# Ten blocks of the next layer's conditioning read in one feed-forward stage instead of two stages

## The chip, the cores and the metric

The kernel runs on one core of a Trainium2 chip. The metric is the time of one launch on the device, in microseconds (us). Before the change three runs took 2421.77, 2423.09 and 2429.4 us; the median is 2423.09.

The engines are named as in the profile: PE is TensorE (matmuls), PEld its weight loads, DVE is VectorE, ACT is ScalarE, SP is SyncE, whose queue issues the weight transfers. All ACT transfers go through ScalarE's own queue.

## The reference

Two layers of a hybrid decoder act on 256 prompt rows and 8 sample rows with the same weights. The conditioning `c` (9 rows: one for the prompt, eight for the samples) goes through one product per layer, and its 9216 columns are the shifts, scales and gates of the layer's three parts:

```python
mod = (jax.nn.silu(c) @ w_ada + b_ada).reshape(B, N_SUB, 3, D_MODEL)
m_shift, m_scale, m_gate = mod[:, :, 0], mod[:, :, 1], mod[:, :, 2]
def sub_in(t, i):
    return rmsnorm(t, norm_pre[i]) * (1.0 + m_scale[:, i, None]) + m_shift[:, i, None]
def sub_out(t, y, i, res):
    return t + res * m_gate[:, i, None] * rmsnorm(y, norm_post[i])
x = sub_out(x, swiglu(sub_in(x, 0), ffn_up[0], ffn_down[0]), 0, FFN_RES)
...
merged = (g_a * ya.astype(x.dtype) + g_b * yb.astype(x.dtype)) @ w_out
x = sub_out(x, merged, 1, 1.0)
x = sub_out(x, swiglu(sub_in(x, 2), ffn_up[1], ffn_down[1]), 2, FFN_RES)
```

`ya` is a RWKV-7 time mixing and `yb` a gated DeltaNet, both fed by one projection `h @ w_in`. All data are 32-bit floats. Nothing of what is computed differs between the two kernels; the product `silu(c) @ w_ada` of the second layer needs only `c`, so it can be done at any time before that layer begins.

## The kernel before

**Stages.** Each layer is a feed-forward part (first FFN), a mixing part, the chunked gated delta rule and the output projection, and a second FFN. An FFN has an up half of 22 turns (two weight tiles of 1024 x 128 a turn, gate and value) and a down half of 8 turns (three tiles a turn). The mixing part has 76 turns of one `w_in` tile each. Between its dense matmuls stand small steps of the two mixers, placed by turn numbers: from turn 5 on, every three turns one pair of RWKV heads is prepared (`prep`), where TensorE sums squares, waits for ScalarE and VectorE, and multiplies again.

**Weights.** Every weight tile of 512 KB goes through a ring of five slots. ScalarE casts it to a high part (L716), VectorE subtracts that part from it (L724), two tiles ahead of TensorE, and TensorE makes three products per k (`linear`). TensorE's matmul helper is L853, so nearly all its rows have that line. `weight_plan` writes down the order in which TensorE uses the tiles, `ring_slots` gives each the slot that was free longest, and SP issues the loads in that order, each after the last use of its slot. In the mixing part one slot holds adaLN tiles only, and the other four hold `w_in` tiles.

**adaLN.** The conditioning product is cut into 18 blocks of 512 columns a layer. A block is five pieces: four unit pieces, each with its own 512 KB tile of `w_ada` (four matmuls on four column groups into bank 7), and a sum piece that adds the groups up. Around the sum ScalarE copies twice: the four groups' rows out of bank 7 (L1363, after the fourth unit), and the block's sums into `modv` (L1367, after the sum). TensorE waits for the first copy before a sum and for the second before the next block's first unit. ScalarE makes these copies at the start of its next turn, behind the casts and the activation of the turn it is in.

How many pieces a turn has is told by `ffn_pieces` and `mix_pieces`. Before the change layer 0 does 4 blocks ahead of everything, 6 in its first FFN, 15 in its mixing part (its own last eight, then seven of layer 1, 75 pieces on 75 turns) and 3 of layer 1 in its second FFN (15 pieces on the first 15 up turns). Layer 1 does its own last eight blocks in its mixing part, 40 pieces: one on each even turn and one on turns 1 and 3. Its FFNs have none.

The second FFN of either layer also carries work on the sampled DeltaNet states in its up half: states of 512 KB come and go on ScalarE's queue, and on odd turns TensorE adds an outer product. In layer 0 the next layer's parameters are loaded in turn 2 as well.

After the down half TensorE sums the squares of the eight output tiles in bank 7 (`mean_square_tiles`), for which it waits until all blocks due so far are in `modv`.

Of the kernel before, what the change touches and what calls it, by code (L numbers as in the profile page):

```python
# [21 lines left out]
NT = D // P  # L22
# [15 lines left out]
FT = D_FF // P  # L38
# [9 lines left out]
ADA_N = 512  # L48
ADA_BLOCKS = 9 * D // ADA_N
ADA_UNITS = 4  # L50
ADA_FIRST, ADA_FFN, ADA_MIX, ADA_LATE = 4, 10, 18, 3
UNITS = 16
HALVES = (slice(0, 64), slice(64, 128))
LN_EXP, SILU_TANH, SIGMOID = "natural_log_exp_and_others", "silu_and_others", "sigmoid_and_others"
# [47 lines left out]

def ffn_pieces(l, i_ffn, turn):

    if l or turn >= (FT + 6, ADA_LATE * (ADA_UNITS + 1))[i_ffn]:
        return 0
    return 2 if i_ffn == 0 and turn in (1, 3) else 1


def ffn_units(l, i_ffn, turn):  # L110

    first = sum(ffn_pieces(l, i_ffn, t) for t in range(turn))
    return sum(n % (ADA_UNITS + 1) < ADA_UNITS for n in range(first, first + ffn_pieces(l, i_ffn, turn)))
# [13 lines left out]

def mix_pieces(l, turn):

    if l == 0:  # L130
        return 1 if turn < 75 else 0
    return 1 if turn % 2 == 0 or turn in (1, 3) else 0


def weight_plan():

    plan = ada_units(0, 0, ADA_FIRST)
    in_mixing = set()
    for l in range(DEPTH):
        units = ada_units(0, ADA_FIRST, ADA_FFN) if l == 0 else []  # L140
        for t in range(FT):
            plan += [(l, "up0", 2 * t), (l, "up0", 2 * t + 1)]
            n = ffn_units(l, 0, t)
            plan, units = plan + units[:n], units[n:]
        for o in range(NT):
            plan += [(l, "down0", 3 * o + n) for n in range(3)]
            n = ffn_units(l, 0, FT + o)
            plan, units = plan + units[:n], units[n:]
        assert not units
        units = ada_units(l, ADA_FFN, ADA_MIX)  # L150
        if l + 1 < DEPTH:
            units += ada_units(l + 1, 0, ADA_FFN)
        first, piece = len(plan), 0
        for t in range(TURNS):
            plan.append((l, *TILES[t]))
            for _ in range(mix_pieces(l, t)):
                if piece % (ADA_UNITS + 1) < ADA_UNITS:
                    plan.append(units.pop(0))
                piece += 1
        assert piece % (ADA_UNITS + 1) == 0  # L160
        in_mixing |= set(range(first, len(plan)))
        plan += [(l, "out", n) for n in range(NT)]
        for t in range(FT):
            plan += [(l, "up1", 2 * t), (l, "up1", 2 * t + 1)]
            n = ffn_units(l, 1, t)
            plan, units = plan + units[:n], units[n:]
        assert not units
        plan += [(l, "down1", n) for n in range(3 * NT)]
    return plan, in_mixing


# [20 lines left out]
def build(nc, I, O):  # L192
    ctx = ExitStack()
    with ctx:
# [493 lines left out]
        plan, in_mixing = weight_plan()  # L688
# [11 lines left out]
        def done(key):  # L700

            return lin_done.nth(where[key] + 1)
# [28 lines left out]
        with nc.Block() as block:  # L731
# [116 lines left out]
            for l in range(DEPTH):  # L848

                @block.tensor  # L850
                def _(pe):
# [38 lines left out]
                    def ada_pieces(n):  # L890
                        for _ in range(n):
                            ada_piece()
# [25 lines left out]
                    def ffn(i_ffn):  # L918
                        pe.wait_ge(h_ready.sem, h_ready.next(pe))
                        for t in range(FT):  # L920
# [7 lines left out]
                            if i_ffn == 1 and t % 2 and t // 2 < H_B:  # L928
                                n = t // 2
# [13 lines left out]
                        for o in range(NT):  # L943
                            if o >= 4:
                                pe.wait_ge(out_taken.sem, out_taken.at(base + o - 3))
                            for n, (k0, kt) in enumerate(DOWN):
                                linear(banks[o % 4][:, 0:T], (f"down{i_ffn}", 3 * o + n), hid_hi[:, k0:k0 + kt],
                                       hid_lo[:, k0:k0 + kt], n == 0, n == 2)
                            if i_ffn == 0:
                                ada_pieces(ffn_pieces(l, 0, FT + o))  # L950
                        if l == 0:
                            pe.wait_ge(ada_taken.sem, ada_taken.nth((ADA_FFN, ADA_MIX + ADA_FFN)[i_ffn]))
                        mean_square_tiles(h)
# [377 lines left out]
                def _(act):  # L1331
# [39 lines left out]
                    def ada_pieces(n):  # L1371
                        for _ in range(n):
                            ada_piece()
# [18 lines left out]
                    def ffn(i_ffn):  # L1392
# [13 lines left out]
                            if i_ffn == 1 and l + 1 < DEPTH and t == 2:  # L1406
                                load_parameters(l + 1)
                        for o in range(NT):
                            if i_ffn == 0:
                                ada_pieces(ffn_pieces(l, 0, FT + o - 1))  # L1410
                            for n in range(3):
                                ahead(act, high, (l, f"down{i_ffn}", 3 * o + n))
                            act.wait_ge(lin_done.sem, done((l, f"down{i_ffn}", 3 * o + 2)))
                            act.copy(y[:, o, :], banks[o % 4][:, 0:T]).then_inc(out_taken.sem, out_taken.one())
                            act.wait_ge(out_taken.sem, out_taken.all())
                            act.activation(h[:, o, :], y[:, o, :], ACT.Square).then_inc(sq_ready.sem, sq_ready.one())
                            act.wait_ge(sq_ready.sem, sq_ready.all())
                        if i_ffn == 1:
                            for n in gk_out:
                                act.wait_ge(n.sem, n.all())  # L1420
                            act.wait_ge(samp_out.sem, samp_out.all())
# [962 lines left out]
```

## Time and profile before

| what | us |
|---|---|
| median of three runs | 2423.09 |
| lowest and highest | 2421.77, 2429.4 |
| the profiled execution's own time | 2427.5 |
| its span in the trace | 2425.8 |
| TensorE matmul busy | 2116.3 (87%) |
| VectorE busy | 1284.9 (53%) |
| ScalarE busy | 916.3 (38%) |

The span is the time between the first and last instruction of the trace, and the profiled execution's own time lies 1.7 us above it. Busy shares are averages over stages that have different limits. The chain that ended last runs through TensorE for 73% of the span, through VectorE for 11%, ScalarE for 5% and transfers for 4%. The mean granted clock of TensorE over the span is 0.899 of full speed. The transfers moved 353.40 MB, 146 GB/s over the span.

### The profile page before, as it was taken

To read this page: it belongs to the slowest core of one execution; us is meant where nothing else is said; L and a number is where in the kernel's file an instruction comes from. 1 tells how busy PE (TensorE), PEld (TensorE's weight loads), DVE (VectorE), ACT (ScalarE), POOL (GpSimd) and SP (SyncE) were. 2 spreads that over 40 slices of the span, in tenths; PEclk is the share of its full clock that TensorE was granted. 3 is DMA by queue.
4 is the path that set the end of the run, shared out by engine and by line. 5 is a ranking of instruction groups with operands and counts; after the bars stand their busy time and mean duration, and the time that the engine had idled before them with its cause. 6 is when DMAs were issued, how large, how long until landed. Compare 5 with 4: busy or idle time off the path is not lost.

```text
span 2425.8 us, 45678 instructions
## 1 busy us (share of the span) xinstructions
PE 2116.3 (87%) x19580; PEld 1892.2 (78%) x19580; DVE 1284.9 (53%) x2159; ACT 916.3 (38%) x1706; POOL 4.8 (0%) x30
## 2 busy tenths in 40 slices
PE   4999688979998996699969996998798989769997
PEld 3889677879777775588969995888797787558897
DVE  3454445644465425577556644455545644447863
ACT  2343343434474204233434443433345640142343
POOL 0000000000000000000000000000000000000000
PEclk7999899989998777899989997888799987679998
DMA  6877455555555414388626653434444443235873
GB/s 220 230 217 206 133 157 161 154 130 142 149 142 142 114 44 124 108 245 231 194 87 180 181 176 99 127 106 117 92 116 131 110 114 96 61 96 170 229 200 97
DMA packets 593720, 353.40 MB, mean 146 GB/s; under 512 B 57140, under 2 KB 554326, under 8 KB 591966
## 3 DMA queue, kind: packets, MB, share of 16 engines
q1 hardware_dynamic: 489344, 302.23, 43.6%
q10 hardware_dynamic: 104174, 48.25, 8.3%
q8 instruction: 155, 2.54, 0.4%
q14 instruction: 47, 0.39, 0.1%
HBM read 332.27 MB, written 18.50 MB: 145 GB/s over the span
## 4 chain that ended last, share of the span: by engine, by line
PE 73%; DVE 11%; ACT 5%; DMA 4%; ACTq 4%; issue 3%; SPq 0%; DVEq 0%
PE bank L853 69%; DMA ring<-in_w_ada 2%; ACTq L618 2%; DVE ring_r L724 1%; PE bank L637 1%; DMA ring<-in_ffn_up 1%; DVE far L1824 1%; ACT w_hi_r L716 1%; DVE big L1824 1%; DVE h L1824 1%; DVE h_r L1824 1%; DVE y L1824 1%; DVE xT L1827 1%; PE bank L650 1%; DMA far<-t_blocks 1%
## 5 line engine op out<-in xcount | busy, mean ns | idle before, releaser
L853 PE MATMUL bank<-big_r,w_hi_r 128*128 128x264 f32 x4160 | 1086.7, 296 | 89.0 <-DVE h_r L1824 75.1
L853 PE MATMUL bank<-big_r,ring_r 128*128 128x264 f32 (+1 forms) x3456 | 1002.7, 290 | 0.0
L853 PEld LDWEIGHTS bank<-big_r,w_hi_r 128*128 128x128 f32 x4160 | 758.8, 194 | 162.8 <-DVE h_r L1824 78.8
L853 PE MATMUL bank<-h_r,w_hi_r 128*128 128x264 f32 x2752 | 805.4, 293 | 0.0
L724 DVE TENSOR_TENSOR ring_r<-ring,w_hi_r 128x1024 fp32r<-128x1024 f32 (+2 forms) x440 | 524.3, 1195 | 474.4 <-ACT w_hi_r L716 470.9
L853 PEld LDWEIGHTS bank<-big_r,ring_r 128*128 128x128 f32 (+1 forms) x3456 | 672.0, 194 | 1.0
L716 ACT CAST w_hi_r<-ring 128x1024 fp32r<-128x1024 f32 (+2 forms) x440 | 451.4, 1026 | 544.9 <-PE bank L853 330.3
L853 PEld LDWEIGHTS bank<-h_r,w_hi_r 128*128 128x128 f32 x2752 | 539.6, 196 | 1.1
L853 PE MATMUL bank<-big,far 64*64 64x64 f32 (+2 forms) x1440 | 161.6, 269 | 0.0
L853 PEld LDWEIGHTS bank<-big,far 64*64 64x64 f32 (+1 forms) x1440 | 126.8, 145 | 7.8 <-issue 7.3
L1824 DVE TENSOR_TENSOR big<-big,bank 128x264 f32<-128x264 f32 (+3 forms) x144 | 66.4, 467 | 106.5 <-PE bank L853 95.1
L853 PE MATMUL bank<-ring,c 128*32 128x256 f32 x1152 | 95.9, 413 | 26.2 <-DMA ring<-in_w_ada 20.5
L853 PE MATMUL bank<-big 128*64 128x64 f32 (+4 forms) x704 | 94.3, 290 | 16.0 <-DVE big L1824 14.4
L853 PEld LDWEIGHTS bank<-big 128*64 128x64 f32 (+2 forms) x704 | 64.9, 170 | 39.5 <-DVE big L1824 19.4
L853 PE MATMUL bank<-far 64*64 64x64 f32 (+2 forms) x928 | 88.8, 255 | 1.1 <-ACT far L1477 1.1
L853 PE MATMUL bank<-h,mean_all 128*128 128x264 f32 x160 | 47.4, 461 | 46.8 <-ACT h L1383 46.8
L853 PEld LDWEIGHTS bank<-h,mean_all 128*128 128x128 f32 x160 | 36.3, 233 | 56.8 <-ACT h L1383 49.3
L853 PE MATMUL bank<-far,big 64*64 64x64 f32 x704 | 78.9, 248 | 0.0
L853 PEld LDWEIGHTS bank<-far 64*64 64x64 f32 (+2 forms) x928 | 64.6, 145 | 15.7 <-issue 12.7
L1827 DVE SCALAR_TENSOR_TENSOR rs<-big,pcol,rs 128x256 f32<-128x256 f32 x78 | 37.8, 485 | 60.1 <-ACT rs L1522 57.9
L853 PEld LDWEIGHTS bank<-far,big 64*64 64x64 f32 x704 | 59.8, 150 | 11.6
L853 PEld LDWEIGHTS bank<-ring,c 128*32 128x32 f32 x1152 | 24.4, 111 | 51.6 <-DMA ring<-in_w_ada 27.4
(290 smaller groups left out, 1966.1 us busy)
## 6 DMA issues: line engine op xcount, KB each, us to landing
ring<-in_ffn_up SPq DMA_DIRECT2D x176, 512.0 KB, 4.2
ring<-in_w_in SPq DMA_DIRECT2D x148, 512.0 KB, 3.8
ring<-in_w_ada SPq DMA_DIRECT2D x144, 512.0 KB, 4.0
ring<-in_ffn_down SPq DMA_DIRECT2D x64, 512.0 KB, 3.7
far<-in_state_gdn_ssm ACTq DMA_DIRECT2D x28, 512.0 KB, 5.5
ring<-in_ffn_down SPq DMA_DIRECT2D x32, 384.0 KB, 3.1
ring<-in_w_out SPq DMA_DIRECT2D x16, 512.0 KB, 3.8
out_sample_gdn_ssm<-far ACTq DMA_DIRECT2D x16, 512.0 KB, 4.7
```

The source lines that it names most:

```text
L618: act.dma_start(into[rows, :, cols], t_blocks[n, part_of, :, :].rearrange("u s t -> s u t")).then_inc(block_out.sem, block_out.one())
L637: i = pe.matmul(banks[2][hf, u * 32:(u + 1) * 32].rearrange("p (a t) -> p a t", t=1 << n), lt[hf, u, :], unit_cols(t_b[hf, u, :], n, 0), s ...
L650: i = pe.matmul(banks[3][hf, u * 32:(u + 1) * 32].rearrange("p (a t) -> p a t", t=1 << n), x_b[hf, u, :], unit_cols(tt_b[hf, u, :], n, 1), ...
L716: act.copy(w_hi[:, m % HI, 0:size], ring[:, slot[n], 0:size]).then_inc(hi_ready.sem, hi_ready.one())
L724: dve.tensor_tensor(ring_r[:, slot[n], 0:size], w, w_hi[:, m % HI, 0:size].bitcast(F32), ALU.subtract).then_inc(lo_ready.sem, lo_ready.one())
L853: return pe.matmul(out, lhsT, rhs, start=start, stop=stop)
L1824: return dve.tensor_tensor(out, a, b, op)
L1827: return dve.scalar_tensor_tensor(out, a, s, b, op0, op1)
```

## The change

The seven blocks of layer 1 that layer 0 did in its mixing part move to layer 0's second FFN, which now does ten. `mix_pieces` no longer distinguishes layers, so layer 0's mixing part has 40 pieces (its own eight blocks), on the same turns as layer 1's. `ffn_pieces` gives the second FFN of layer 0 two pieces on each of the first 20 up turns, one on each of the last two, and one on each of the eight down turns: 50 pieces. The plan of weights, TensorE's and ScalarE's loops over the down half follow, with one more call at the end of ScalarE's.

```diff
-ADA_FIRST, ADA_FFN, ADA_MIX, ADA_LATE = 4, 10, 18, 3
+ADA_FIRST, ADA_FFN, ADA_MIX, ADA_LATE = 4, 10, 18, 10
...
-    if l or turn >= (FT + 6, ADA_LATE * (ADA_UNITS + 1))[i_ffn]:
+    if l or (i_ffn == 0 and turn >= FT + 6):
         return 0
-    return 2 if i_ffn == 0 and turn in (1, 3) else 1
+    return 2 if turn in (1, 3) or (i_ffn and turn < 20) else 1
...
 def mix_pieces(l, turn):
 
-    if l == 0:
-        return 1 if turn < 75 else 0
     return 1 if turn % 2 == 0 or turn in (1, 3) else 0
...
+        for o in range(NT):
+            plan += [(l, "down1", 3 * o + n) for n in range(3)]
+            n = ffn_units(l, 1, FT + o)
+            plan, units = plan + units[:n], units[n:]
         assert not units
-        plan += [(l, "down1", n) for n in range(3 * NT)]
...
-                            if i_ffn == 0:
-                                ada_pieces(ffn_pieces(l, 0, FT + o))
+                            ada_pieces(ffn_pieces(l, i_ffn, FT + o))
                         if l == 0:
                             pe.wait_ge(ada_taken.sem, ada_taken.nth((ADA_FFN, ADA_MIX + ADA_FFN)[i_ffn]))
                         mean_square_tiles(h)
...
-                            if i_ffn == 0:
-                                ada_pieces(ffn_pieces(l, 0, FT + o - 1))
+                            ada_pieces(ffn_pieces(l, i_ffn, FT + o - 1))
...
                             act.wait_ge(sq_ready.sem, sq_ready.all())
+                        ada_pieces(ffn_pieces(l, i_ffn, FT + NT - 1))
```

On SP's queue, at the start of layer 0's mixing part, `in_w_in` being the projection's tiles and `in_w_ada` the adaLN tiles. Before:

```order
L837 DMA ring<-in_w_in 128x8x128
L837 DMA ring<-in_w_ada 128x2x512
L837 DMA ring<-in_w_in 128x8x128
L837 DMA ring<-in_w_ada 128x2x512
L837 DMA ring<-in_w_in 128x8x128 x2
L837 DMA ring<-in_w_ada 128x2x512
```

The same place now:

```order
L838 DMA ring<-in_w_in 128x8x128
L838 DMA ring<-in_w_ada 128x2x512
L838 DMA ring<-in_w_in 128x8x128 x3
L838 DMA ring<-in_w_ada 128x2x512
L838 DMA ring<-in_w_in 128x8x128 x2
L838 DMA ring<-in_w_ada 128x2x512
```

Behind the fifth turn an adaLN tile comes with every second or fourth `w_in` tile instead of with every one or two.

On SP's queue, from the output projection (`in_w_out`) into layer 0's second FFN (`in_ffn_up`). Before:

```order
L837 DMA ring<-in_w_out 128x8x128 x7
L837 DMA ring<-in_ffn_up 128x8x128 x2
L837 DMA ring<-in_w_ada 128x2x512
L837 DMA ring<-in_ffn_up 128x8x128 x2
L837 DMA ring<-in_w_ada 128x2x512
```

The same place now:

```order
L838 DMA ring<-in_w_out 128x8x128 x8
L838 DMA ring<-in_ffn_up 128x8x128 x2
L838 DMA ring<-in_w_ada 128x2x512 x2
L838 DMA ring<-in_ffn_up 128x8x128 x2
L838 DMA ring<-in_w_ada 128x2x512 x2
```

Each pair of up tiles is now followed by two adaLN tiles (by one where one of the two pieces is a sum), on twenty turns instead of twelve of fifteen with one.

On ScalarE, the last turn of the down half of layer 0's second FFN: casts of weight tiles, the output's copy to `y` and its square. Before:

```order
L716 CAST w_hi_r<-ring 128x1024 x2
L1414 COPY y<-bank 128x264
L1416 ACTIVATE h<-y 128x264
L1422 ACT_TABLE_LOAD
L1377 ACTIVATE rs<-bank,epsc 128x264
```

The same place now, with the turn's first copy:

```order
L1363 COPY ada_rows<-bank 128x256
L717 CAST w_hi_r<-ring 128x768
L717 CAST w_hi_r<-ring 128x1024 x2
L1413 COPY y<-bank 128x264
L1415 ACTIVATE h<-y 128x264
L1367 COPY modv<-bank 128x36
L1422 ACT_TABLE_LOAD
L1377 ACTIVATE rs<-bank,epsc 128x264
```

The tenth block's copy of its sums to `modv` now stands behind the last output's square, and TensorE's mean square behind that copy.

## Rows read from the trace of the kernel before

**Rows 1.** Stages by windows: from:to, length, busy by engine, PEclk, DMA share, GB/s.

```profile
53.40:206.00 152.60, 147.03 (x1232) 136.10 (x1232) 77.98 (x111) 54.89 (x75) 0.00 (x0) 0.99 0.75 216
206.00:280.50 74.50, 73.44 (x584) 70.35 (x584) 28.01 (x27) 31.94 (x45) 0.00 (x0) 0.98 0.70 199
...
304.70:820.00 515.30, 469.86 (x5510) 410.75 (x5510) 266.97 (x566) 237.06 (x545) 0.00 (x0) 0.94 0.55 149
...
1000.50:1169.90 169.40, 162.88 (x1208) 145.69 (x1208) 120.42 (x145) 53.87 (x72) 0.00 (x0) 0.96 0.80 224
1169.90:1238.75 68.85, 67.77 (x544) 66.90 (x544) 29.29 (x34) 31.31 (x42) 0.00 (x0) 1.00 0.65 188
...
1489.00:2011.50 522.50, 467.06 (x5258) 420.94 (x5258) 265.95 (x562) 232.51 (x531) 0.00 (x0) 0.89 0.44 118
...
2188.70:2337.70 149.00, 147.62 (x1088) 136.34 (x1088) 120.71 (x144) 52.26 (x66) 0.00 (x0) 0.98 0.72 207
```

In the order of these rows: layer 0's first FFN, up and down half; its mixing part; its second FFN, up and down half; layer 1's mixing part; layer 1's second FFN, up half.

**Rows 2.** TensorE's waits in layer 0's mixing part: us, times, longest.

```profile
PE bank L853 <- DMA ring<-in_w_ada: 11.1, 11, 1.8
...
PE bank L853 <- DVE big L1824: 5.5, 7, 2.0
PE bank L853 <- ACT modv L1367: 3.1, 2, 2.0
PE bank L853 <- ACT ada_rows L1363: 2.8, 1, 2.8
```

**Rows 3.** TensorE's waits in layer 1's mixing part.

```profile
PE bank L853 <- DVE big L1824: 19.4, 11, 4.5
```

**Rows 4.** Windows from early mixing to the first inversion: layer 0, then layer 1.

```profile
314.70:503.40 188.70, 165.88 (x1640) 144.95 (x1640) 99.26 (x199) 81.90 (x197) 0.00 (x0) 0.98 0.57 158
1499.00:1702.90 203.90, 177.61 (x1550) 160.71 (x1550) 98.95 (x199) 80.68 (x191) 0.00 (x0) 0.86 0.44 121
```

**Rows 5.** Timeline, TensorE, layer 0: start, us, instruction, idle before and its releaser.

```profile
339.60 0.70 PE L853 MATMUL bank<-far,ones_half 128*128 128x256 f32 x2
...
349.49 0.70 PE L853 MATMUL bank<-far,ones_half 128*128 128x256 f32 x2 [1.10 <-DVE big L1824]
```

**Rows 6.** Timeline, TensorE, layer 1, the same two matmuls.

```profile
1526.77 0.70 PE L853 MATMUL bank<-far,ones_half 128*128 128x256 f32 x2
...
1536.67 0.70 PE L853 MATMUL bank<-far,ones_half 128*128 128x256 f32 x2 [2.61 <-DVE big L1824]
```

**Rows 7.** Timeline, TensorE, layer 0's second FFN: a unit piece and a sum.

```profile
1008.74 0.64 PE L853 MATMUL bank<-ring,c 128*32 128x256 f32 x8
...
1042.41 0.52 PE L853 MATMUL bank<-sel,ada_rows 128*128 128x18 f32 x4
```

**Rows 8.** Window: the turns of that up half that have pieces.

```profile
1008.70:1122.30 113.60, 110.01 (x805) 94.58 (x805) 77.69 (x95) 34.79 (x47) 0.00 (x0) 0.95 0.90 252
```

**Rows 9.** TensorE's wait for a block's copy in layer 0's first FFN.

```profile
PE bank L853 <- ACT modv L1367: 0.9, 1, 0.9
```

**Rows 10.** TensorE's wait for subtracted tiles in layer 0's second FFN.

```profile
PE bank L853 <- DVE ring_r L724: 5.1, 4, 2.0
```

**Rows 11.** Timeline, end of that FFN: mean square on TensorE, last square on ScalarE.

```profile
1233.95 3.72 PE L853 MATMUL bank<-h,mean_all 128*128 128x264 f32 x16
...
1234.56 0.42 ACT L1416 ACTIVATE h<-y 128x264 f32<-128x264 f32 x1
```

**Rows 12.** Transfers, 1010 to 1120 us: count, KB each, median us from issue to landing.

```profile
ring<-in_ffn_up SPq DMA_DIRECT2D x28, 512.0 KB, 5.7
```

**Rows 13.** The page's groups: cast and subtraction; busy, mean ns, idle before.

```profile
L724 DVE TENSOR_TENSOR ring_r<-ring,w_hi_r 128x1024 fp32r<-128x1024 f32 (+2 forms) x440 | 524.3, 1195 | 474.4 <-ACT w_hi_r L716 470.9
...
L716 ACT CAST w_hi_r<-ring 128x1024 fp32r<-128x1024 f32 (+2 forms) x440 | 451.4, 1026 | 544.9 <-PE bank L853 330.3
```

## The prediction

> **What bounds the kernel now.** I read the table of stages first, because one average over the span hides two kinds of stage [rows 1]. In the feed-forward stages TensorE is busy nearly throughout (162.88 of 169.40 us in the first half of layer 0's second FFN): each us of TensorE work put there is paid. The mixing part is another matter: 469.86 of 515.30 us are busy in layer 0, and the busy time itself stretches when the clock falls. So the question is what seven blocks cost where TensorE is full, and what their absence gives back where it is not.
>
> The second thing to see is that the trace already holds the mixing part as it will be. Layer 1 runs 40 pieces there, on the turns on which layer 0 will run them after the change. Layer 0 runs 75 pieces in 515.30 us at a mean granted clock of 0.94, layer 1 runs 40 in 522.50 us at 0.89 [rows 1]. Fewer pieces, longer stage.
>
> The waits say why. In layer 0 TensorE waits 11.1 us for adaLN tiles, 3.1 and 2.8 us for the copies of a block's sums: 17.0 us that belong to the pieces [rows 2]. For VectorE's head preparation it waits 5.5 us there, but 19.4 us in layer 1 [rows 2, 3]. The same stretch, from the fourth or fifth turn to the first inversion, takes 188.70 us at clock 0.98 in layer 0 and 203.90 us at 0.86 in layer 1 [rows 4]. In the timeline the first two norm matmuls of the preparation (the rows with ones_half) stand 9.89 us apart in layer 0 and 9.90 us in layer 1 [rows 5, 6], although a piece more lies between them in layer 0: the period belongs to ScalarE and VectorE, and a piece only fills TensorE's wait. In layer 0 the wait before the second is 1.10 us, in layer 1 it is 2.61 us, and what follows it in layer 1 runs at the lower of the two clock levels (1.2 GHz instead of 2.4).
>
> **The change part by part.** The sum goes against the profiled execution's own 2427.5 us (span 2425.8 and 1.7 around it), 4.4 us above the median 2423.09 of runs between 2421.77 and 2429.4. A block is four unit pieces, each with a 512 KB tile, and one sum piece. The mixing part loses 28 units and 7 sums. The second FFN had 15 pieces (12 units, 3 sums) in its up half. It gets 42 there (34 units, 8 sums) and 8 (6 units, 2 sums) in its down half.
>
> *Mixing part.* Layer 0 becomes what layer 1 is: 522.50 - 515.30 = +7.2 us [rows 1]. It is made of +15.2 in the preparation [rows 4] and about -8 in the rest. Ends: -8, if the clock does not fall in the preparation and only the rest's gain stays; +15, if the clock falls and the rest gives nothing. I take +7.2.
>
> *Up half of the second FFN.* A unit is 0.64 us on TensorE, a sum 0.52 [rows 7]. So 22 units and 5 sums are 16.7 us, on an engine with nothing to hide them: 186.1 us is the lower end. But the tiles must also arrive. The half moves 224 GB/s x 169.40 us = 37.9 MB [rows 1], and 22 tiles of 0.524 MB make it 49.5. In the stretch that now holds the adaLN tiles beside the sampled states the DMA engines are busy at 0.90 and move 252 GB/s [rows 8], so this stretch has a tenth in hand, not a half. After the change twenty turns hold all but the last four up tiles and two adaLN tiles (3.1 MB): 46.3 MB at 252 GB/s are 184 us, and two turns at the 6.9 us of the first FFN (152.60 / 22) add 14: 198 us. Then the hand-overs: with two pieces a turn, eight times a sum stands in one turn with the piece before or after it, and TensorE then waits for ScalarE, whose copies stand behind its next two casts. The one such place before, in the first FFN, cost 0.9 us [rows 9]. Eight are 7 us, of which I count 4, since part falls where TensorE would wait for a tile anyway. That makes 202 us: +32.6. The price per piece that this half pays now leads to the same place: against layer 1's same half (149.00 us with no pieces) the 15 cost 20.4 us, 1.36 each, parameter loads included, and 27 more at that price are +37. The upper end is in rival C.
>
> What is queued behind these waits: the loads stand in one SP queue and each waits for the tile five places earlier, so a late piece on TensorE also delays the issue of the next turn's up tiles. Behind ScalarE's copies stand the casts of the next up tiles, behind these VectorE's subtractions, and TensorE waits for the latter (5.1 us now [rows 10]).
>
> *Down half.* Six units and two sums: 4.9 us by the piece. The first FFN's down half, with six pieces, takes 74.50 against 68.85 us [rows 1], 0.94 each, so eight are 7.5. I take +6. The tiles hide under the down matmuls there.
>
> *End of the FFN.* TensorE now must see the last block's copy before it may write bank 7 for the mean square. That copy stands on ScalarE behind the last output's copy and square. Before, TensorE began at 1233.95, and ScalarE's square ran from 1234.56 for 0.42 us, to 1234.98 [rows 11]: 1.0 us of delay at least, plus a small copy. I take 1.4, ends 1.0 and 2.5. All 16 mean-square records shift with it.
>
> *Nothing else.* The count of all matmuls, casts, copies and bytes stays. Layer 1 still reads its first ten blocks long after they are written, and its own stages keep their order.
>
> Sum: 7.2 + 32.6 + 6 + 1.4 = +47 us: 2474.7 by the profiled execution, 2470 by the median.
>
> **The rivals.**
> A is the forecast: up half limited by the transfers at the rate seen now. 2470, own range 2458 to 2482, chance 0.58.
>
> B, the transfers have room. If 252 GB/s is only what was asked for, the pieces cost TensorE's own time: 16.7 + 4.9 + 1.0 + 7.2 = +30, 2453; with the mixing part at -8 instead, 2438. For it speaks that TensorE waited for late tiles only 5.1 us in this stage [rows 10]. Against it the share of 0.90, and that a tile of up weights already takes 5.7 us to land [rows 12]. The Trainium skill (DMA: Bandwidth & Descriptors, Specifications) gives about 358 GB/s as the HBM limit of a core and full line rate from 512 bytes on; by that figure 49.5 MB would take an estimated 138 us and never bind, which is this case. The trace agrees only in part: 252 GB/s at share 0.90 points to a ceiling near 280. Chance 0.17.
>
> C, the ring of five slots turns into a chain. With four tiles a turn the first up tile of a turn is issued only when the turn before the last one ends. It must land (5.7 us now [rows 12], 7.8 with one tile more of 2.1 us ahead of it), be cast (1.03) and subtracted (1.20) [rows 13]: 10.0 us a turn. Twenty turns and the last two make 214 us, +45; with all hand-overs exposed +52. With the rest +60 to +67: 2483 to 2490, and 2498 if the mixing part takes its upper end. For it speaks that any longer wait of TensorE also lowers its clock (0.95 in this stretch now [rows 8]); against it, that landing times include queueing, which is partly counted twice. Chance 0.16.
>
> D, faster: the mixing part gives everything back. Its 17.0 us of waits for pieces [rows 2] and the pieces' own 21.6 us on TensorE (28 x 0.64 + 7 x 0.52) go, 38.6 in all, against 16.7 + 4.9 + 1.0 = 22.6 in the FFN: -16, 2407. It decides as soon as the mixing part ends under 515.3 - 22.6 = 492.7 us. Against it stands layer 1, which has this very schedule and takes 522.50. Chance 0.05.
>
> E, no change: the mixing part gives back 16 to 30 of the 38.6 and the FFN pays only TensorE's price. Chance 0.04.
>
> **How the numbers follow.** A measurement here can tell about 0.3% (7.3 us) from no change. D alone is faster, 0.05. E alone is within, 0.04. A, B and C are slower, 0.91. The range runs from the low end of B, 2438, to the high end of C with a margin for the mixing part's own uncertainty, 2503.
>
> **What would show it.** Right: layer 0's mixing part at 515 to 530 us with a clock near 0.89, and longer waits for VectorE in the preparation. The up half near 202 us with a DMA share near 0.9 over its first twenty turns, and waits for the subtraction (late up tiles) of some 15 us or more where 5.1 stood. The down half near 75, and mean-square matmuls that begin 1 to 2 us after the last down matmul. An up half at 186 with few waits would be B; over 212 with TensorE's clock well under 0.95, C. A mixing part under 500 us would make the main reading of layer 1 wrong.

## The result and the profile after

The changed kernel took 2483.47 us (median of four runs, 2478.11 to 2491.06). The kernel before took 2422.43 (four runs, 2418.89 to 2429.4). The ratio is 1.0251, with a 95% interval of 1.0213 to 1.0288: slower by 61 us. A second series of five runs of the changed kernel, later, gave 1.0217 (1.0193 to 1.0241). The medians of the two series lie 5 us apart and the ratios 8 us, so differences of that size between runs of different series are not read here.

The profiled execution of the changed kernel took 2478.11 us, span 2476.4, mean granted clock 0.887. That is 50.6 us more span than before. The table sets the stages beside each other; a stage ends where VectorE starts to scale the output `y`.

| stage | before | after | difference |
|---|---|---|---|
| up to the end of layer 0's first FFN | 280.52 | 276.31 | -4.2 |
| layer 0: mixing, delta rule, output projection | 695.32 | 699.23 | +3.9 |
| layer 0: second FFN | 262.91 | 317.71 | +54.8 |
| layer 1: first FFN | 225.82 | 225.34 | -0.5 |
| layer 1: mixing, delta rule, output projection | 699.76 | 697.01 | -2.8 |
| layer 1: second FFN | 242.23 | 241.58 | -0.7 |

The first row and the last three are stages that the change does not touch, and their differences, 8.2 us shorter in all, are what one execution differs from another. The two stages that it touches are 58.7 us longer, and all that is clear of such differences stands in layer 0's second FFN.

The windows of the changed kernel (from:to, length, busy time of TensorE, its weight loads, VectorE, ScalarE and GpSimd, granted clock, DMA share, GB/s), in this order: layer 0's mixing part; its preparation up to the first inversion; the second FFN's up half and down half; and the turns of that up half with two pieces:

```profile
300.50:819.80 519.30, 466.61 (x5258) 420.38 (x5258) 266.81 (x566) 232.46 (x531) 0.00 (x0) 0.89 0.45 119
310.50:510.70 200.20, 175.00 (x1548) 158.48 (x1548) 98.95 (x199) 79.77 (x191) 0.00 (x0) 0.88 0.45 123
1000.00:1216.10 216.10, 191.07 (x1403) 165.06 (x1403) 120.48 (x144) 56.74 (x82) 0.00 (x0) 0.88 0.77 225
1216.10:1293.25 77.15, 75.21 (x600) 70.88 (x600) 29.32 (x33) 32.08 (x46) 0.00 (x0) 0.98 0.76 219
1008.70:1200.00 191.30, 168.14 (x1241) 143.62 (x1232) 109.26 (x131) 51.06 (x75) 0.00 (x0) 0.88 0.81 238
```

Against [rows 1] the mixing part grew from 515.30 to 519.30 us, and against [rows 4] its preparation from 188.70 to 200.20. The up half grew from 169.40 to 216.10 us, +46.7. Read it as TensorE's time and the gaps in it. Idle time rose from 6.5 to 25.0 us, +18.5. Busy time rose from 162.88 to 191.07, +28.2; the 27 pieces account for 16.7 of that at the durations of [rows 7], and the other 11.5 is slower work: the granted clock fell from 0.96 to 0.88. The down half grew by 8.3. The DMA share fell below the 0.90 of [rows 8], and so did the rate, to 238 GB/s.

TensorE's waits in the second FFN of the changed kernel (us, times, longest):

```profile
PE bank L854 <- ACT modv L1367: 13.1, 5, 7.6
...
PE bank L854 <- ACT ada_rows L1363: 7.5, 4, 3.6
PE bank L854 <- DVE ring_r L725: 3.3, 2, 1.9
```

TensorE waits 20.6 us, in nine places (eight of them, 19.8 us, in the up half), for the two small copies that ScalarE makes around a block's sum; the one such place of the first FFN before cost 0.9 us [rows 9]. For late tiles, which come to it through VectorE's subtraction, it waits less than before [rows 10]: 3.3 us.

The longest of the nine, in the timeline of TensorE and ScalarE (start, us, instruction, idle time before and its releaser; ACTq is ScalarE issuing a transfer):

```profile
1022.90 1.05 ACT L717 CAST w_hi_r<-ring 128x1024 fp32r<-128x1024 f32 x1 [0.84 <-DMA ring<-in_ffn_up]
...
1023.86 0.39 ACT L1402 ACTIVATE big<-bank 128x264 f32<-128x264 f32 x1
...
1024.27 0.39 ACTq L1772 DMA_DIRECT2D out_sample_gdn_ssm<-far  x1
...
1024.69 0.57 ACTq L1333 DMA_DIRECT2D far<-in_b_ada  x1
...
1025.56 0.51 PE L854 MATMUL bank<-sel,ada_rows 128*128 128x18 f32 x4
...
1032.39 0.72 ACTq L1356 DMA_DIRECT2D out_sample_gdn_conv<-in_state_gdn_conv  x1
1033.46 0.19 ACT L1367 COPY modv<-bank 128x36 f32<-128x36 f32 x1 [9.22 <-issue]
1033.70 1.08 PE L854 MATMUL bank<-ring,c 128*32 128x256 f32 x8 [7.63 <-ACT modv L1367]
```

The sum ends at 1026.07. The next block's first unit is the second piece of the same turn, and it needs the copy to `modv`. ScalarE is then in the middle of turn 2, where it issues the next layer's parameter loads one after the other. The copy takes 0.19 us and comes 7.4 us late. The unit itself then takes 1.08 us instead of 0.64, and dense matmuls behind it begin 0.22 us apart instead of 0.12, as they do at the lower clock level: the long wait also costs the clock.

Of the other seven waits in the up half, five (10.1 us) stand behind a late up tile. The chain of work of the changed kernel shows one (start, us, what):

```profile
1091.87 7.91 DMA ring<-in_ffn_up
...
1099.80 0.02 ACT w_hi_r L717
...
1100.75 0.39 ACT big L1402
...
1101.58 0.38 ACT ada_rows L1363
...
1102.01 19.75 PE bank L854 x136
```

The load starts when TensorE is done with the ring slot. ScalarE casts the tile once it has landed, then makes its activation and the copy, and TensorE waits for the copy. The chain passes through seven such up tiles in this half, each 4.7 to 8.2 us from issue to landing; in the kernel before, it passes through two there.

In the mixing part the waits became those of layer 1. TensorE in layer 0's mixing part, changed kernel:

```profile
PE bank L854 <- DVE big L1824: 19.4, 11, 4.5
...
PE bank L854 <- DMA ring<-in_w_ada: 3.6, 2, 2.0
```

The first line answers to 5.5 us in [rows 2] and equals [rows 3] to the digit; the second answers to 11.1 us.

### The profile page after: what moved, and what is told of

Its sections match the earlier page's. It is cut to its first block, busy times and chain, and to the rows that moved or that the text cites. A ratio compares the mean times of both kernels' runs of the same rounds, so it can differ in the third digit from the quotient of the medians.

```text
span 2476.4 us, 45688 instructions
## 1 busy us (share of the span) xinstructions
PE 2142.5 (87%) x19580; PEld 1918.4 (77%) x19580; DVE 1285.0 (52%) x2159; ACT 915.4 (37%) x1706; POOL 4.8 (0%) x30
## 4 chain that ended last, share of the span: by engine, by line
PE 72%; DVE 12%; ACT 5%; DMA 5%; ACTq 3%; issue 3%; SPq 0%; DVEq 0%
PE bank L854 68%; DMA ring<-in_ffn_up 2%; ACTq L619 2%; DVE far L1824 1%; PE bank L638 1%; DVE ring_r L725 1%; ACT w_hi_r L717 1%; DVE big L1824 1%; DMA ring<-in_w_ada 1%; DVE h L1824 1%; DVE h_r L1824 1%; DVE y L1824 1%; DVE xT L1827 1%; PE bank L651 1%; DVE h L1875 1%
## 5 line engine op out<-in xcount | busy, mean ns | idle before, releaser
L854 PE MATMUL bank<-big,far 64*64 64x64 f32 (+2 forms) x1440 | 170.8, 276 | 0.0
L638 PE MATMUL bank<-far 64*64 64x32 f32 x768 | 33.4, 253 | 40.5 <-DMA far<-t_blocks 40.5
```

The lines of the kernel that those rows point to most:

```text
L638: i = pe.matmul(banks[2][hf, u * 32:(u + 1) * 32].rearrange("p (a t) -> p a t", t=1 << n), lt[hf, u, :], unit_cols(t_b[hf, u, :], n, 0), s ...
L854: return pe.matmul(out, lhsT, rhs, start=start, stop=stop)
```

## The experiments

Two theories stood after the result. By the first, the loss above TensorE's own price is the hand-overs: with two pieces a turn a sum falls into the turn of its neighbours, and the copy is queued on ScalarE behind casts and transfers. By the second, it is the bytes: tiles come too late. A third question was whether the mixing part gives anything back, and a fourth what the preparation's slower clock costs. Each quoted expectation carries its theories with it; a number in one holds for that text alone. Where one reckons with 204.1 us for the changed kernel's preparation, that window ran 3.9 us past the first inversion, which the trace puts at 510.7; 200.20 is the right figure.

### Pieces in the rhythm two, two, one

Five pieces on every three turns, so that a block is spread over three turns and the sum stands alone in the third, with a turn's end between each copy and its use. Same tiles, same bytes, 50 pieces in all; 37 of them fall into the up half and 13 into the down half, instead of 42 and 8.

```diff
-    return 2 if turn in (1, 3) or (i_ffn and turn < 20) else 1
+    if i_ffn:
+        return 1 if turn % 3 == 2 else 2
+    return 2 if turn in (1, 3) else 1
```

> Layer 0's second FFN has its 50 pieces in the rhythm two, two, one, so that a sum always stands alone in its turn and the next block's first unit in the turn after it. The bytes are the same, 37 pieces fall into the up half (42 in the changed kernel) and 13 into the down half. Theory 1 (hand-overs): the 20.6 us that TensorE waits there for ScalarE's two copies (13.1 and 7.5) go to under 3 us, little takes their place, and the time falls by 15 to 22 us against the changed kernel, to about 2465. Theory 2 (transfers): the copies were late only because the up tiles are late; the waits move to the subtracted tiles (3.3 us now, then 12 or more) and the time falls by 0 to 6 us.

Measured: 2458.97 us (2450.12 to 2464.34), ratio 1.0152 (1.0122 to 1.0181). The window over the whole second FFN of this run, and TensorE's waits in it:

```profile
1001.60:1273.42 271.82, 255.11 (x2003) 227.55 (x2003) 149.53 (x178) 88.58 (x128) 0.00 (x0) 0.95 0.81 241
```

```profile
PE bank L856 <- DVE ring_r L727: 10.0, 10, 2.3
...
PE bank L856 <- ACT modv L1369: 2.3, 2, 1.5
```

The stage takes 271.8 us where the changed kernel took 293.25. The waits for the copies fall from 20.6 to 2.3 us, and a part of them, 6.7 us, returns as waits for late tiles (3.3 to 10.0). The clock rises from 0.90 over the stage to 0.95. So the places of the pieces alone were worth some 20 us (21.4 against this profile of the changed kernel, 17.6 against that of the second series, whose stage took 289.4), with no byte fewer.

### The same pieces with small tiles

Each unit of these blocks loads 64 columns of a weight row in place of 512, and TensorE multiplies these 64 four times over, so its work is the same and an eighth of the bytes moves. The other 448 columns are left out, so layer 1's conditioning lacks them.

```diff
+                        cols = 64 if m and t // ADA_UNITS < ADA_FFN else ADA_N
...
+                            if ada[b][0] and ada[b][1] < ADA_FFN:
+                                out = out.rearrange("p (a t) -> p a t", a=4)
+                                rhs = ring[:, slot[n], 64 * (g % 2):64 * (g % 2) + 64].unsqueeze(1).to_broadcast([P, 4, 64])
```

> The changed kernel, with each adaLN tile of layer 0's second FFN cut to 64 KB (64 of its 512 columns are loaded, and TensorE multiplies these four times over, so its work is the same; layer 1's conditioning is left wrong by that). 18.4 MB fewer are moved there. Theory 1 (hand-overs): the order of ScalarE's copies is as before; the wait behind the parameter loads (7.6 us) stays, the others shrink to below 1 us each, time falls by some 8 to 14 us. Theory 2 (transfers): the up half falls from 216 to 180 to 186 us, TensorE's own price, and the time by 30 us or more.

Measured: 2459.71 us (2456.21 to 2466.0), ratio 1.0161 (1.0138 to 1.0185). The same window and waits of this run:

```profile
1002.40:1277.51 275.11, 258.29 (x2003) 227.14 (x2003) 149.59 (x177) 88.87 (x128) 0.00 (x0) 0.94 0.62 175
```

```profile
PE bank L855 <- ACT modv L1371: 11.1, 5, 7.0
...
PE bank L855 <- ACT ada_rows L1367: 2.8, 4, 1.2
```

No wait for late tiles is left, and the waits for the copies shrink to 13.9 us although the order of the pieces is the same. So the bytes count as well, by a way that the waits alone would not have told: a copy stands behind casts, and a cast waits for its tile. In the changed kernel the cast at 1099.80 starts after 2.14 us of idle time that a late up tile ended, and the copy to `ada_rows` behind it comes at 1101.58, for which TensorE waited 3.59 us. The run changes the bytes and not the order in which the five slots come free: with small tiles the chain still passes through five up tiles in the up half, 3.7 to 7.2 us each. So what the hand-overs cost in this run holds the late issue of the up tiles as well; no run changed the ring to tell the two apart.

### Both together

> The rhythm two, two, one and the 64 KB tiles together (the same part of the conditioning is left wrong). The floor of this FFN with ten blocks: TensorE's own price, 28 units of 0.64 us and 7 sums of 0.52 us over the kernel before plus 1 to 2 us at its end. Both theories: second FFN at 258 to 264 us from first matmul to the end of its mean square (238 before, 293 changed), 30 to 35 us under the changed kernel. If the gains of the two edits apart add up to this one, they are two prices; if each alone reaches most of it, they are one price seen twice.

Measured: 2447.12 us (2441.44 to 2449.74), ratio 1.0099 (1.0074 to 1.0123).

```profile
995.50:1259.14 263.64, 253.68 (x2003) 226.79 (x2003) 149.32 (x177) 88.45 (x128) 0.00 (x0) 0.95 0.65 183
```

The stage's window settles the sum. It took 238.25 us before. With both edits it takes 263.64, +25.4, and of these +23.0 are busy time (253.68 against 230.66): TensorE's own price of seven blocks, 22.6 us in the prediction. With only the bytes added (the two-two-one run) it is +33.6; with only the hand-overs added (small tiles) +36.9; with both, the changed kernel, +55.0. So the pieces cost 25.4, the bytes alone 8.2, the hand-overs alone 11.5, and 9.9 us more come only where both meet. The second series' profile has 289.4 in place of 293.25 for this stage, so each of these is good to some 4 us at best.

### The mixing part alone

Forty pieces in layer 0's mixing part, as changed, and three blocks in its second FFN, as before. The seven blocks that the change moves are left out.

```diff
-ADA_FIRST, ADA_FFN, ADA_MIX, ADA_LATE = 4, 10, 18, 10
+ADA_FIRST, ADA_FFN, ADA_MIX, ADA_LATE = 4, 10, 18, 3
...
-    return 2 if turn in (1, 3) or (i_ffn and turn < 20) else 1
+    return 2 if i_ffn == 0 and turn in (1, 3) else 1
```

> The mixing half of the change alone: layer 0's mixing part has 40 pieces as in the changed kernel, the second FFN keeps three blocks in 15 pieces as before, and the other seven blocks of layer 1 are left out. 28 units and 7 sums less work than either kernel. My theory (TensorE only waits there, and at a lower clock): mixing part 3 to 8 us longer than before, time 2423 to 2431, no faster than the kernel before. Rival (the mixing part pays for its pieces): 15 to 38 us faster than the kernel before, 2385 to 2408.

Measured: 2428.81 us over ten runs (2418.49 to 2439.12), ratio 1.0022 (0.9999 to 1.0045): between nothing and +11 us, best value +5. Its mixing part in the profile:

```profile
304.10:820.00 515.90, 462.13 (x5259) 416.60 (x5259) 266.80 (x566) 232.44 (x531) 0.00 (x0) 0.90 0.44 120
```

Thirty-five pieces fewer, 21.6 us by [rows 7], and the part is no shorter than the 515.30 of [rows 1]: TensorE's busy time falls by 7.7 us only (469.86 to 462.13), since the clock falls from 0.94 to 0.90, and its idle time grows by 8.3. This kills the rival by which the mixing part pays for the move.

The runs of this study give more such parts, one profile each. With 75 pieces in layer 0 (the kernel before, and the two runs below that fill layer 1 of it) the window takes 514.9 to 518.3 us, with 40 pieces (seven runs without filler there) 515.7 to 520.2. The means are 516.2 and 517.8.

### The parameter loads one turn later

The 7.63-us wait belongs to one place, so the loads were moved from turn 2 to turn 3.

```diff
-                            if i_ffn == 1 and l + 1 < DEPTH and t == 2:
+                            if i_ffn == 1 and l + 1 < DEPTH and t == 3:
```

> The changed kernel with the loads of layer 1's parameters, 18 issues on ScalarE's queue, in turn 3 of the second FFN's up half instead of turn 2. In turn 2 a sum and the next block's first unit stand together, and TensorE waited 7.6 us for the copy that stood behind these issues; in turn 3 two units stand together and need no copy. Theory 1 (a hand-over costs what stands ahead of the copy on ScalarE): TensorE's wait for that copy goes from 13.1 us over five places to 5 to 7 us, and the time falls by 5 to 8 us against the changed kernel. Theory 2 (the transfers set the pace, the wait only shows it): the same time is waited later for subtracted tiles, and the time stays within 2 us.

Measured: 2471.54 us (2462.4 to 2487.98), ratio 1.0202 (1.017 to 1.0233), against 1.0217 (1.0193 to 1.0241) for the unchanged order in the second series. TensorE's waits in the second FFN of this run:

```profile
PE bank L854 <- ACT ada_rows L1363: 11.8, 4, 5.4
...
PE bank L854 <- ACT modv L1367: 9.3, 5, 4.1
...
PE bank L854 <- DVE ring_r L725: 2.7, 3, 1.4
```

The longest wait is gone, yet the copies' waits together are 21.1 us where they were 20.6 (this profile is of the longest of the six executions, 2487.98 us): the loads now hold up a copy to `ada_rows` instead. A gain of a few us can't be told from none. With both copies in the way of two pieces a turn, moving one obstacle moves the wait. Changing the rhythm of the pieces, above, did help.

### The changed kernel again

> The changed kernel once more, so that the small differences of the other experiments have it beside them on one chip. Both theories: 2475 to 2490 us; second FFN of layer 0 at 285 to 295 us, waits for ScalarE's copies near 20 us there. By the spread of the runs so far (13 us between lowest and highest) differences under 8 us between kernels of two calls say nothing.

Measured: 2478.36 us (2468.31 to 2481.8), ratio 1.0217. The waits for the copies in its second FFN are 12.5 and 6.9 us, 19.4 in all, and the stage's shape is the same.

### Filling the turns without a piece

In the changed kernel's layer 0, four matmuls of 212 columns into a free part of bank 7 on each odd turn of the preparation that has no piece; the same in layer 1 of the kernel before. They add work and no information, and test whether pieces were worth their time as something for TensorE to do.

```diff
+                        if l == 0 and t < PREP0 + 3 * NT and not mix_pieces(l, t):
...
+                            for g in range(4):
+                                mm(banks[7][32 * g:32 * g + 32, 300:512], c32[:, g, :], c32[:, :, :].rearrange("p j r -> p (j r)")[:, 0:212],
```

> The changed kernel; on the 12 odd turns from 5 to 27 of layer 0's mixing part, where the removed pieces stood, TensorE does four matmuls of 212 columns into unused columns of bank 7, on data that is there already: no tile, no copy, nothing reads them. Theory 1 (the clock): the stretch to the first inversion, 204.1 us at granted clock 0.87 in the changed kernel, goes back to 188 to 193 us at 0.95 or more, and the time falls by 8 to 15 us against the changed kernel. Rival (only VectorE's period counts, the clock is a symptom): the stretch stays at 200 to 208 us, and the time stays or rises by up to 7 us (12 fills of 0.55 us).

> The kernel before, with the same fill on the same odd turns of layer 1's mixing part, which never had pieces there. Theory 1 (the clock): layer 1's stretch to the first inversion, 203.9 us at clock 0.86, falls to 188 to 193 us, the whole kernel is 8 to 15 us faster than the kernel before (2406 to 2414), and beats both. Rival: no faster than the kernel before, at most 7 us slower.

Measured: 2474.93 us (2461.74 to 2479.64), ratio 1.0221 (1.019 to 1.0252), for the first, and 2415.68 (2407.15 to 2428.85), ratio 0.9989 (0.9968 to 1.001), for the second. The preparation of the first, in the profile:

```profile
311.70:509.20 197.50, 176.42 (x1645) 154.17 (x1645) 99.13 (x198) 79.75 (x191) 0.00 (x0) 0.92 0.45 125
```

The stretch is 2.7 us shorter than in the changed kernel, with more matmuls in it and the clock at 0.92 instead of 0.88. The medians show no gain in either kernel. Filler on a turn without a piece shortens the waits for VectorE only a little (from 2.60 to 1.92 us and from 4.46 to 4.13 in the changed kernel); that led to the next pair.

### Filling the wait itself

Twelve such matmuls directly ahead of the step that waits for VectorE in each of the eight preparations: in layer 1 of the kernel before, and in both layers of the changed kernel.

```diff
+                        if l == 1 and t - PREP0 in range(3, 3 * NT + 1, 3):
...
+                            for g in range(12):
+                                mm(banks[7][32 * (g % 4):32 * (g % 4) + 32, 300:512], c32[:, g % 4, :],
+                                   c32[:, :, :].rearrange("p j r -> p (j r)")[:, 0:212], free, free)
```

> The kernel before, with twelve matmuls of 212 columns (some 1.6 us, on data that is there, read by nothing) ahead of each of the eight product steps of layer 1's head preparation, where TensorE waits 15.8 us in eight waits for VectorE. Theory 1 (TensorE's idle time there lets its clock fall, and the matmuls behind it run at half rate): no dense turn at half rate is left, clock 0.97 or more, the stretch to the first inversion falls from 203.9 to 188 to 194 us, and the kernel is 8 to 14 us faster than before. Rival (the fall has another cause, such as the light work of the product steps themselves): half-rate turns stay, the stretch stays at 200 us or more, and the time is within 5 us of before or above it.

> The changed kernel with the same twelve matmuls at the same eight places in both layers' mixing parts. Theory 1: both stretches at 188 to 194 us, 18 to 28 us faster than the changed kernel beside it. Rival: both at 200 us or more, within 8 us of the changed kernel. If one layer's stretch falls and the other's does not, chance in where the clock falls is larger than the effect.

Measured for the kernel before with filler: 2417.01 us over twelve runs (2410.17 to 2424.03), ratio 0.9975 (0.9959 to 0.999). From the first matmul of layer 1's mixing part to the first inversion, kernel before:

```profile
1489.00:1702.90 213.90, 186.47 (x1606) 168.79 (x1606) 102.37 (x203) 82.71 (x196) 0.00 (x0) 0.86 0.44 120
```

and with the filler:

```profile
1489.90:1692.30 202.40, 185.00 (x1796) 163.93 (x1796) 102.45 (x203) 82.73 (x196) 0.00 (x0) 0.92 0.46 127
```

The trace has 190 more matmul records there (two for each filler matmul), and yet TensorE's busy time is a little less, because the clock is 0.92 instead of 0.86. One execution's stretch is not the next one's: without filler layer 1 took 206.2 to 219.6 us over nine profiles of this study. With filler it took 202.40 here and 202.20 in the other run.

The chain of waits tells how. Dense turns of one tile, in layer 1 of the kernel before (start, us, engine, line, count):

```profile
1536.67 15.76 PE bank L853 x100
...
1615.24 16.31 PE bank L853 x100
...
1658.39 9.56 PE bank L853 x100
```

A hundred matmuls take 9.56 us at the upper clock level and 15.8 to 16.3 where the clock has fallen. The slow turn at 1536.67 follows a wait of 2.61 us [rows 6], the one at 1615.24 the longest wait of [rows 3], 4.5 us. The length of a wait does not settle it alone: a wait of 2.79 us in the same stretch was followed by a fast turn, and one of 2.82 in the changed kernel's layer 0. In the sixteen stretches without filler and with 40 pieces, one profile each, the wait of 4.5 to 5.2 us was followed by slow matmuls every time, that of 2.6 us in fifteen, that of 2.8 us in ten, and the waits under 1 us never. In the run with the filler these slow turns remain:

```profile
1608.55 14.23 PE bank L853 x100
1632.61 13.64 PE bank L853 x92
```

The gain was expected at 8 to 14 us and is 0.25%, about 6 us (2 to 10 by the interval). It is the one version here that is faster than both kernels. Theory 1 came out in part: in the expectation's window, which begins 10 us later, the stretch fell from 203.9 to 192.4 us, and the slow turn at 1536.67 is gone. But two slow turns are left, which it had said would go. So idle time is part of the cause; that something else, such as the rival's light work of the product steps, has a part in it is not excluded.

For the changed kernel with filler in both layers: 2465.32 us (2463.17 to 2475.44), ratio 1.0184 (1.0159 to 1.021). That is 13 us less by the medians than the second series without filler (1.0193 to 1.0241), 8 by the ratios, and the two intervals still overlap; 18 to 28 had been expected, though both stretches fell into the range expected for them (189.6 and 192.2 us in that window). In layer 0, where 40 pieces without filler gave 207.1 to 211.1 us from the first matmul to the first inversion (seven profiles), this run has 199.6. With 75 pieces it had been 197.9 to 198.7 (three profiles). So filler does for the preparation most of what the pieces had done: it stands in a wait, and the clock stays higher.

One slow turn remains in layer 0 and two in layer 1 (100 matmuls in 15.73 us and 92 in 13.66). Layer 0's, in the chain first and then its first matmul in the timeline:

```profile
421.95 16.89 PE bank L854 x100
```

```profile
421.95 1.22 PE L854 MATMUL bank<-far,ones_half 128*128 128x256 f32 x2 [3.26 <-DVE big L1832]
```

This is the turn of the longest wait, 4.46 us in the changed kernel. Twelve matmuls left 3.26 us of it, and the turn stayed slow. The next wait, 1.60 us in both layers, was followed by 92 matmuls in 9.00 us in layer 0 and by the 13.66 in layer 1. Whether more filler there would help was not tried.

The Trainium skill says of the clock that "the default state is throttled, and activity releases the throttle" (TensorE: Matmul & The Clock Gate, Part 1: The HAM clock gate). These runs agree with it where the filler raised the clock of the stretch from 0.86 to 0.92; the turns behind what was left of the waits stayed slow.

## Why the prediction was right, and where it failed

The time came out in the range, 13 us above the 2470 forecast, and on the slower side as foreseen. That the forecast was this near is partly luck. The first median lies just outside the forecast's own range of 2458 to 2482, and the second series' inside it. The profiled execution is 50.6 us longer, near the +47, because the stages that the change does not touch were 8.2 us shorter in it; the others grew by 58.7. And of the two stages, one was taken too high and one too low.

*Mixing part, +7.2.* By the profile +3.9 up to the end of the output projection, +5 (0 to +11) for the edit alone: inside the ends given, and by the means of the profiles only +1.6. One pair of profiles was a thin base: layer 1's own preparation, from which the +15.2 came, varied from 206.2 to 219.6 us. The template was right in kind: the preparation takes 200.20 us at clock 0.88, where layer 1 took 203.90 at 0.86 [rows 4], with the same 19.4 us of waits. It is +11.5 instead of +15.2. Two slow turns grew by about as much, in the changed kernel's chain:

```profile
344.98 15.77 PE bank L854 x100
...
423.54 16.15 PE bank L854 x100
```

Before, the turns at 349.49 and 427.09 took 9.58 and 9.57 us each: 12.8 us. The rest of the part gave back 7.5 where about 8 was said.

*Up half, +32.6: the steps that failed.* It measured +46.7. The sum had three parts above the old time: TensorE's price 16.7, transfers 12, hand-overs 4. The hand-overs were mis-sized. They were priced from the one place in the first FFN that the trace showed, 0.9 us [rows 9], eight times, and half of that was taken as hidden. Eight of them measured 19.8 us, up to 7.6 at one place. What the price left out was what ScalarE does in that particular turn: casts that themselves wait for tiles, state transfers, and in turn 2 the parameter loads. The prediction named this queue (copies behind the next casts) but took the duration from a stage with fewer bytes, and it did not follow the late tile through ScalarE's cast to the copy, where five of the eight waits came from.

A second part was missing: 11.5 us of slower clock behind these waits. In its place stood 12 us for transfers as waits for tiles, "some 15 us or more" for the subtraction. That wait went down to 3.3: ScalarE's late copies stopped TensorE first, and where the two-two-one rhythm took these away, it was 10.0 again. Nor did the transfers run at the rate seen before, as the forecast had it: the turns with two pieces moved 238 GB/s at a share of 0.81, under the 252 at 0.90 of [rows 8]. So the term of 12 was wrong in form. The bytes were real: alone they cost 8.2 us, and 9.9 more through the hand-overs. By parts the half is 169.4 + 16.7 + 11.5 of slower work + 18.5 of idle time = 216.1.

*Down half and tail, +7.4.* Measured +8.3. The tail went as worked out, as the changed kernel's timeline shows:

```profile
1287.04 0.52 PE L854 MATMUL bank<-sel,ada_rows 128*128 128x18 f32 x4
...
1287.65 0.42 ACT L1415 ACTIVATE h<-y 128x264 f32<-128x264 f32 x1
1288.11 0.19 ACT L1367 COPY modv<-bank 128x36 f32<-128x36 f32 x1
...
1288.35 3.83 PE L854 MATMUL bank<-h,mean_all 128*128 128x264 f32 x16 [0.79 <-ACT modv L1367]
```

The sum starts at 1287.04 behind the last down matmul, and the mean square 1.31 us later, behind the square and the copy; 1.4 was taken. The sum's own 0.52 us is part of that and also of the down half's price, so the copy itself cost 0.79. In [rows 11] it began before the square.

*The rivals.* B, transfers with room, falls: small tiles made the changed kernel faster, and with the two-two-one rhythm they still take 8.2 us off the stage. TensorE's own price is nearly what the run with both edits pays. But the ceiling near 280 that the text on B reads from share and rate is not there: over 6 us of the turns with pieces the kernel before moved 335 GB/s, and the changed kernel 358:

```profile
1060.00:1066.00 6.00, 6.00 (x45) 4.60 (x44) 3.42 (x2) 1.98 (x2) 0.00 (x0) 1.00 1.08 335
```

```profile
1096.00:1102.00 6.00, 2.42 (x24) 1.80 (x22) 3.81 (x3) 2.76 (x4) 0.00 (x0) 1.00 1.09 358
```

The Trainium skill's 358 GB/s for a core (DMA: Bandwidth & Descriptors, Specifications) was touched in that short stretch, and far from reached on average: 238 GB/s in the turns with two pieces, 241 over the stage of the two-two-one run. It was no guide to the time, since late tiles cost time at average rates well below it. C forecast 2483 to 2490, where the first median lies, and its sign, an up half over 212 us with the clock well under 0.95, was met: 216.10 at 0.88. Its mechanism happened in part. The chain does pass through up tiles that were issued when TensorE freed a slot, seven times where it was twice. But it does so in seven of 22 turns and not in each, and mostly through ScalarE's copies: for the subtraction that C named, TensorE waited 3.3 us. Nor did the median landing time of the up tiles grow as C reckoned; it stayed at 5.8 us against 5.7 [rows 12]:

```profile
ring<-in_ffn_up SPq DMA_DIRECT2D x37, 512.0 KB, 5.8
```

Its remark that a longer wait lowers the clock held behind the long waits and not behind each. D and E fall with the run of the mixing part alone.

## What to carry to other kernels

Work that fills the waits of one stage costs its full time in a stage that has none, and taking it out of the first stage need not shorten it: look for a stage in the same trace that already runs without it. When small pieces are put closer together, price each hand-over by what stands on the other engine's queue in that very turn, and by whether that queue waits for a tile whose load this very wait delays, not by the cheapest such place elsewhere; and place the pieces so that a turn's end lies between a hand-over and its use (two, two, one instead of two a turn took some 20 us off the stage at the same bytes).

## What the runs showed of the hardware

A TensorE wait of 4.5 us or more in the preparation was followed by slow matmuls in all sixteen stretches without filler, and the two such turns shown above took 16.15 and 16.31 us in place of 9.6, so the wait cost more behind it than in itself. Behind waits of 2.6 to 2.8 us the turn was slow in most stretches and fast in others. Twelve matmuls without purpose in each of layer 1's eight waits of this kind raised the clock of the stretch from 0.86 to 0.92 and paid for themselves, with a gain of 0.25% (0.1 to 0.41) on the kernel before. Where 3.26 us of the longest wait remained, the turn stayed slow.

Nineteen transfer issues in a row, a state's and eighteen for the parameters, kept ScalarE from its next copy for 9.2 us.
